# A mixture-of-experts block on one core: order of the last two experts, two-bank squares and half-tile stores in the last norm

## The diff under test

Loads and products of the last two experts (30 and 31) are put in another order: gate/up of 30, gate/up of 31, down of 30, down of 31. Expert 31's gathered product then needs no wait for 30's down product; 30's scatter comes between the two down products, and 31's transposed SwiGLU goes to its own buffer, actT_end. The end no longer has a scatter of expert 30 or a SwiGLU between the last gate/up and the last down product. In the last norm the banks of a token tile are allocated as one 1024-wide tensor, and one ScalarE instruction squares and sums both; the VectorE addition of the two halves goes away, and each tile's square root stands right behind its squares. The output is stored by four DMAs of 128 x 512 instead of two of 128 x 1024. (Context lines of the diff are cut.)

```diff
--- before.py
+++ after.py
@@ -45,6 +45,9 @@
...
 assert MIX_CHUNKS % MIX_RING == 0
+PIECES = [(e, m) for e in range(N_EXP - 2) for m in range(EXP_PIECES)]
+PIECES += [(e, m) for lo, hi in ((0, GU_PIECES), (GU_PIECES, EXP_PIECES)) for e in (N_EXP - 2, N_EXP - 1) for m in range(lo, hi)]
+PLACE = {em: q for q, em in enumerate(PIECES)}
 N_SLOTS = 10
@@ -180,7 +183,7 @@
...
         gfin_b = slot[END_SLOT][:, 0:D]
-        junk = slot[END_SLOT][:, D:D + 512]
+        junk = [slot[END_SLOT][:, D:2 * D], yo[:, 1, :]]
 
@@ -188,6 +191,7 @@
...
         hg = flat(GL)[:, 0:1024].rearrange("p (k i s) -> p k i s", k=KT, i=2)
+        actT_end = flat(GL)[:, 0:512].rearrange("p (j h s) -> p j h s", h=2, s=SLOTS)
         selWT = flat(GL)[:, 1024:1536].rearrange("p (i n) -> p i n", i=2)
@@ -208,8 +212,8 @@
...
         pj = [bank("pj0"), bank("pj1")]
-        ps = [bank("s0"), bank("s1")]
-        pt, po = bank("pt"), bank("po")
+        acc_pair = [ctx.enter_context(nc.psum_tensor(n, [P, 1024], F32)) for n in ("s", "pt")]
+        ps, (pt, po) = ([both[:, 0:512], both[:, 512:1024]] for both in acc_pair)
         ga, gb = bank("ga"), bank("gb")
@@ -260,8 +264,7 @@
...
 
-        sumsq3, sum3_ready, rms3, final_ready, out_stored = (
-            sem(n) for n in ("sumsq3", "sum3_ready", "rms3", "final_ready", "out_stored"))
+        sumsq3, rms3, final_ready, out_stored = (sem(n) for n in ("sumsq3", "rms3", "final_ready", "out_stored"))
 
@@ -326,7 +329,7 @@
...
                     sp.wait_ge(chunk_done, MIX_CHUNKS + 2 * USER_BEFORE[q] + 2)
-                (load_piece if q + 1 < ALL_PIECES else load_last_piece)(q // EXP_PIECES, q % EXP_PIECES, s)
+                (load_piece if q + 1 < ALL_PIECES else load_last_piece)(*PIECES[q], s)
             sp.wait_ge(flag_ready, 1)
@@ -338,9 +341,11 @@
...
             for t in range(TT):
-                sp.wait_ge(final_ready, 2 * t + 2)
-                sp.dma_start(out[0, t * P:(t + 1) * P, :], yo[:, t, :]).then_inc(out_stored, 16)
-            sp.wait_ge(out_stored, 16 * TT)
+                for h in range(2):
+                    sp.wait_ge(final_ready, 2 * t + h + 1)
+                    sp.dma_start(out[0, t * P:(t + 1) * P, h * 512:(h + 1) * 512],
+                                 yo[:, t, h * 512:(h + 1) * 512]).then_inc(out_stored, 16)
+            sp.wait_ge(out_stored, 16 * TT * 2)
 
@@ -580,9 +585,9 @@
...
 
-            def actT_copy(n):
+            def actT_copy(n, to=actT):
                 act.wait_ge(act_transposed, n + 1)
-                act.activation(actT, pj[0][:, :].rearrange("p (j h s) -> p j h s", h=2, s=SLOTS), ACT.Identity).then_inc(actT_ready, 1)
+                act.activation(to, pj[0][:, :].rearrange("p (j h s) -> p j h s", h=2, s=SLOTS), ACT.Identity).then_inc(actT_ready, 1)
 
@@ -594,7 +599,7 @@
...
             hg_copy(0)
-            for n in range(N_EXP):
+            for n in range(N_EXP - 1):
                 sigmoid_of(n)
@@ -603,10 +608,15 @@
...
                     selWT_copy(n // 2)
-                if n == N_EXP - 1:
-                    act.wait_ge(flag_ready, 1)
-                    over = act.value_load(flag_i[0:1, 0:1], min_val=0, max_val=1)
-                Y_copy(n)
+                if n < N_EXP - 2:
+                    Y_copy(n)
+            sigmoid_of(N_EXP - 1)
+            act.wait_ge(chunk_done, MIX_CHUNKS + ALL_CHUNKS - DN_CHUNKS)
+            act.activation(Y, gb[:, :], ACT.Identity).then_inc(y_ready, 1)
+            actT_copy(N_EXP - 1, actT_end)
+            act.wait_ge(flag_ready, 1)
+            over = act.value_load(flag_i[0:1, 0:1], min_val=0, max_val=1)
+            Y_copy(N_EXP - 1)
             with act.If(over > 0):
@@ -628,12 +638,8 @@
...
                 act.wait_ge(scattered, TT * N_EXP - 1 + t)
-                for h in range(2):
-                    act.activation(junk, acc[t][h][:, :], ACT.Square,
-                                   accum_out=stat[:, 40 + 2 * t + h:41 + 2 * t + h]).then_inc(sumsq3, 1)
-                    act.wait_ge(sumsq3, 2 * t + h + 1)
-            for t in range(TT):
-                act.wait_ge(sum3_ready, t + 1)
+                act.activation(junk[t], acc_pair[t][:, :], ACT.Square, accum_out=stat[:, 66 + t:67 + t]).then_inc(sumsq3, 1)
+                act.wait_ge(sumsq3, t + 1)
                 act.activation(stat[:, 64 + t:65 + t], stat[:, 66 + t:67 + t], ACT.Sqrt, scale=1.0 / D,
@@ -936,8 +942,8 @@
...
 
-            def glu_of(n):
-                dve.wait_ge(chunk_done, n * EXP_CHUNKS + (MIX_CHUNKS + GU_CHUNKS))
+            def glu_of(n, chunks=None):
+                dve.wait_ge(chunk_done, n * EXP_CHUNKS + (MIX_CHUNKS + GU_CHUNKS) if chunks is None else chunks)
                 v.tensor_scalar(gate, pj[0][:, :], LIMIT, None, ALU.min).then_inc(gate_ready, 1)
@@ -958,7 +964,7 @@
...
             for n in range(N_EXP):
-                glu_of(n)
+                glu_of(n, MIX_CHUNKS + ALL_CHUNKS - 2 * DN_CHUNKS if n == N_EXP - 1 else None)
                 if n == 0:
@@ -995,9 +1001,6 @@
...
             for t in range(TT):
-                dve.wait_ge(sumsq3, 2 * t + 2)
-                v.tensor_tensor(stat[:, 66 + t:67 + t], stat[:, 40 + 2 * t:41 + 2 * t], stat[:, 41 + 2 * t:42 + 2 * t],
-                                ALU.add).then_inc(sum3_ready, 1)
                 dve.wait_ge(rms3, t + 2)
@@ -1221,7 +1224,7 @@
...
 
-            def down(i, chunk_at):
+            def down(i, chunk_at, actT=actT):
                 mm(gb[:, :], onehot[:, i, :], bdn[:, :], start=True, stop=False)
@@ -1244,16 +1247,19 @@
...
             pe.wait_ge(bgu_split, 1)
-            for n in range(N_EXP):
+            def chunk_of(n, c):
+                q = PLACE[n, c // 2]
+                if c % 2 == 0:
+                    pe.wait_ge(loaded[SLOT_OF[q]], 16 * USES[q])
+                elif q == ALL_PIECES - 1:
+                    pe.wait_ge(end_loaded, 16)
+                return slot[SLOT_OF[q]][:, c % 2 * CHUNK:(c % 2 + 1) * CHUNK]
+
+            for n in range(N_EXP - 1):
                 p, i = divmod(n, 2)
...
                 def chunk_at(c):
-                    q = n * EXP_PIECES + c // 2
-                    if c % 2 == 0:
-                        pe.wait_ge(loaded[SLOT_OF[q]], 16 * USES[q])
-                    elif q == ALL_PIECES - 1:
-                        pe.wait_ge(end_loaded, 16)
-                    return slot[SLOT_OF[q]][:, c % 2 * CHUNK:(c % 2 + 1) * CHUNK]
+                    return chunk_of(n, c)
 
@@ -1283,12 +1289,25 @@
...
                     scatter(1 - i, 1, n == 1)
+                if n == N_EXP - 2:
+                    break
                 pe.wait_ge(actT_ready, n + 1)
...
                     add_residual((n - 20) // 2, n % 2)
+            pe.wait_ge(actT_ready, N_EXP - 1)
+            pe.wait_ge(selwt_ready, PAIRS)
+            gate_up(1, lambda c: chunk_of(N_EXP - 1, c))
+            down(0, lambda c: chunk_of(N_EXP - 2, c))
+            pe.wait_ge(act_ready, N_EXP)
+            transpose_act()
+            pe.wait_ge(y_ready, N_EXP - 1)
+            for t in range(TT):
+                scatter(0, t)
+            pe.wait_ge(actT_ready, N_EXP)
+            down(1, lambda c: chunk_of(N_EXP - 1, c), actT_end)
             over = pe.value_load(flag_i[0:1, 0:1], min_val=0, max_val=1)
```

## What the kernel has to compute

```python
def moe_ffn(h, w_router, b_router, w_gate_up, b_gate_up, w_down, b_down):
    ...
    for e in range(N_EXPERTS):                       # 32
        gu = t @ w_gate_up[e] + b_gate_up[e]         # 1024 x 2048
        gate = jnp.minimum(gu[:, :D_FF], SWIGLU_LIMIT)
        up = jnp.clip(gu[:, D_FF:], -SWIGLU_LIMIT, SWIGLU_LIMIT)
        glu = gate * jax.nn.sigmoid(SWIGLU_ALPHA * gate)
        y = ((up + 1.0) * glu) @ w_down[e] + b_down[e]   # 1024 x 1024
        out = out + combine[:, e:e + 1] * y
    return out.reshape(bsz, s, d)

def rmsnorm(x, g):
    y = xf * lax.rsqrt(jnp.mean(xf * xf, axis=-1, keepdims=True) + RMS_EPS)
    return (y * g.astype(jnp.float32)).astype(x.dtype)

    x = x + moe_ffn(rmsnorm(x, g_ffn), ...)
    return rmsnorm(x, g_final)
```

## Baseline

| | us |
|---|---|
| median of 3 executions | 1251.7 |
| lowest, highest | 1251.38, 1252.92 |
| span of the profiled execution | 1249.1 |

### Profiler output for the unedited kernel

One profiled execution on the slowest core, in us unless ns is written; L12 is line 12 of the kernel. 1 busy time (PEld: TensorE's weight loads), 2 busy tenths in 40 slices (PEclk: granted clock), 3 DMA queues, 4 the chain that ended last, 5 costly groups with the idle time before them and its releaser, 6 DMA issues.

```text
span 1249.1 us, 14760 instructions
## 1 busy us (share of the span) xinstructions
PE 1170.3 (94%) x6454; PEld 612.9 (49%) x6454; DVE 360.1 (29%) x623; ACT 254.1 (20%) x411; POOL 133.9 (11%) x80
## 2 busy tenths in 40 slices
PE   4989999999999999999999899999999999999986
PEld 4989899999633333433333333333333333333321
DVE  5885978654310101111010101121110101010101
ACT  3445656634210000100000000001000001000002
POOL 5433332564000000000000000000000000000000
PEclk9989899999999999999999999999999999999999
DMA  9844344458999999999999999999999999999993
GB/s 249 283 136 136 114 157 136 140 176 318 429 427 426 427 429 428 428 427 427 428 427 428 428 427 428 427 429 427 428 427 427 428 427 427 428 428 427 427 427 162
DMA packets 73642, 449.84 MB, mean 360 GB/s; under 512 B 6876, under 2 KB 47912, under 8 KB 48872
## 3 DMA queue, kind: packets, MB, share of 16 engines
q1 hardware_dynamic: 72920, 447.03, 87.5%
q0 software_dynamic: 656, 1.84, 0.6%
HBM read 447.80 MB, written 1.05 MB: 359 GB/s over the span
## 4 chain that ended last, share of the span: by engine, by line
PE 58%; DMA 35%; ACT 2%; DVE 2%; issue 1%; POOL 1%; SPq 0%; DVEq 0%; ACTq 0%
DMA slot<-in_w_gate_up 34%; PE pj L1208 16%; PE pj L1053 16%; PE gb L1232 12%; PE gb L1195 3%; PE pt L1239 2%; PE s L1239 2%; PE pj L1220 1%; PE ga L1195 1%; ACT w_hi L457 1%; DMA mix<-in_w_in 1%; PE gb L1225 1%; PE s L1095 1%; PE pj L1201 1%; DVE w_lo L674 1%
## 5 line engine op out<-in xcount | busy, mean ns | idle before, releaser
L1208 PE MATMUL pj<-slot,GL 128*64 128x512 f32 x2048 | 455.7, 597 | 34.7 <-DMA slot<-in_w_gate_up 34.6
L1208 PEld LDWEIGHTS pj<-slot,GL 128*64 128x64 f32 x2048 | 141.3, 137 | 332.6 <-issue 263.1
L941 DVE TENSOR_SCALAR V<-pj 128x512 f32<-128x512 f32 x32 | 22.1, 692 | 736.4 <-PE pj L1208 736.4
L1232 PE MATMUL gb<-slot,V 128*64 128x512 f32 x1024 | 226.8, 595 | 0.0
L1053 PE MATMUL pj<-hT_hi,w_hi 128*128 128x256 f32 x448 | 130.7, 292 | 14.8 <-DVE hT_lo L679 8.5
L1232 PEld LDWEIGHTS gb<-slot,V 128*64 128x64 f32 x1024 | 70.7, 137 | 135.8 <-issue 135.8
L392 POOL TENSOR_TENSOR w_lo<-mix,w_hi 128x1024 fp32r<-128x1024 f32 x40 | 111.8, 2796 | 171.4 <-ACT w_hi L457 171.4
L1053 PE MATMUL pj<-hT_hi,w_lo 128*128 128x256 f32 x448 | 128.2, 286 | 0.0
L1053 PE MATMUL pj<-hT_lo,w_hi 128*128 128x256 f32 x448 | 128.2, 286 | 0.0
L581 ACT ACTIVATE V<-V 128x512 f32<-128x512 f32 x32 | 20.2, 630 | 518.8 <-DVE V L941 518.8
L421 POOL DMA_DIRECT2D slot<-in_g_final x1 | 0.6, 579 | 913.2 <-PE pj L1208 913.2
(11 more groups left out here) (278 smaller groups left out, 1062.7 us busy)
## 6 DMA issues: line engine op xcount, KB each, us to landing
slot<-in_w_gate_up SPq DMA_DIRECT2D x128, 2048.0 KB, 41.3
slot<-in_w_down SPq DMA_DIRECT2D x63, 2048.0 KB, 43.0
mix<-in_w_in SPq DMA_DIRECT2D x28, 1024.0 KB, 6.1
mix<-in_w_lru_out SPq DMA_DIRECT2D x4, 1024.0 KB, 5.1
mix<-in_w_fox_out SPq DMA_DIRECT2D x4, 1024.0 KB, 5.6
mix<-in_w_o SPq DMA_DIRECT2D x4, 1024.0 KB, 5.0
slot<-in_w_down SPq DMA_DIRECT2D x2, 1024.0 KB, 45.1
x_sb<-in_x SPq DMA_DIRECT2D x2, 512.0 KB, 4.4
```

The source lines that it names most:

```text
L941: v.tensor_scalar(gate, pj[0][:, :], LIMIT, None, ALU.min).then_inc(gate_ready, 1)
L1208: last = mm(pj[q // 2][h:h + SLOTS, :], hg[:, c, i, :], w[:, q * 512:(q + 1) * 512], start=False, stop=(c == GU_CHUNKS - 1))
L1232: last = mm(gb[h:h + SLOTS, :], actT[:, f % 4, f // 4, :], w[:, a * D + q * 512:a * D + (q + 1) * 512], start=False, stop=(f == KT - 1))
```

## Expected

DMA queues were taken to set the pace until about 1221 us, then TensorE and the norm's chain. Savings of 1.5 us (experts), 2.0 (norm) and 0.4 (last store) sum to 3.9, giving 1247.8 us, range 1246.6 to 1249.1.

## Timing with the edit

New time over old: 0.9964, so close to no change.

| | median us | lowest to highest | executions |
|---|---|---|---|
| before | 1251.38 | 1249.38 to 1252.92 | 5 |
| changed | 1246.9 | 1245.32 to 1247.6 | 5 |

The ratio is 0.9964, 95% interval 0.9953 to 0.9975: 4.5 us faster, between 3.1 and 5.9. The span of the profiled execution went from 1249.1 to 1245.9 us, 3.2 us. The changed kernel's executions took 1.7 to 1.8 us longer than their spans, and the one that was profiled (1247.6) was its slowest; by the same distance the one profiled before would have taken about 1250.8 us, 0.6 under its median. So the difference of the spans is a little small, and within the interval of the ratio.

What follows compares the result with a forecast made beforehand.

Steps and rivals of the forecast that it cites:

- third term: Output stores at the kernel's end: a last store of half the size lands about 0.4 us sooner.
- That the transfers end when they did: Weight loads: order changes only among pieces of equal size, so transfers should end when they do now.
- The order of the experts: TensorE, experts 30 and 31: 2.4 us of waits taken off, 0.9 us given back for expert 30's scatter, 1.5 us saved.
- The strongest way to a slower kernel: Last down product: brief TensorE starvation lowers its clock, about 6 us lost, 1254 us; chance of slower 0.03.
- The norm: Last norm, first square to end of last scaling: about 4.8 us instead of 6.83, 2.0 us saved.

## Afterwards

### Why the prediction was right on the total, and wrong in its third term

The forecast was 1247.8 us, 3.9 less; measured were 1246.9 us and 4.5 less (3.1 to 5.9). The gain comes from two places that add up, each shown by a run of its own. With only the order of the last two experts changed the kernel took 0.9978 (0.9969 to 0.9987) of its time, 2.8 us less; with only the norm's squares changed 0.9986 (0.9977 to 0.9995), 1.8 us less; with both and the old stores 0.9958 (0.9944 to 0.9971). The half-tile stores add nothing that the executions show, and in the traces they take about 1 us away. That the forecast came within 0.6 us is in part luck. In the traces its three terms missed by +0.7 us (experts), +0.2 us (norm) and -1.6 us (stores: 0.4 us foreseen as a gain, 1.2 us lost), and these misses partly cancel; the spans of the two profiled executions differ by 3.2 us.

**That the transfers end when they did: right.** The last weight piece that TensorE had to wait for landed at 1221.15 us before and at 1221.13 us after. Agreement that close is chance, as from trace to trace this moves by about 1 us: with only the norm's squares changed it landed at 1222.09 us, with the new order and the stores shared by two engines at 1222.01 us.

**The order of the experts, 1.5 us foreseen: right mechanism, size off.** From the landing of that piece to the end of the last down product it is 16.0 us before and 13.85 us after, 2.2 us less. The main cause is the SwiGLU of expert 31: before, clamp, sigmoid and two products stood on VectorE and ScalarE from 1224.90 to 1227.90 us, 3.0 us between the last gate/up product and its transposes; after, they run under expert 30's down product. The term went wrong in its sum. It took off 2.0 us for TensorE's wait for the SwiGLU and 0.4 us for its wait for a weight piece, and gave back 0.9 us for expert 30's scatter, which now stands whole between the down products. But the 2.0 us were already what is left of 3.0 us with the first tile's scatter, 1.1 us, under it, so the scatter was counted twice. Right would have been the 3.0 us of the chain less about 0.9, or the 2.0 us of the wait with nothing given back. The 0.4 us should not have been taken off: that wait ends with the landing, and in the changed kernel 1.2 us of waiting for expert 30's second down piece stand in its place. TensorE was still ahead of the transfers there, and only the work behind their landing counts. The two errors, 0.9 us too little and 0.4 us too much, partly cancel.

**The clock.** In the kernel before it was granted at a mean of 0.79 in the window from 1190 to 1198 us, a part of it at 1.2 instead of 2.4 GHz, and 16 matmuls that take 3.65 us at 2.4 GHz took 5.35 us; in the changed kernel it held. A reader of the two traces could take this for the gain. It is not: with the order alone changed the clock fell in the same place with the same 5.35 us, and from there to the end of the last down product it was 43.2 us, as in the changed kernel, against 45.2 before. The kernel with both changes and the old stores, the fastest of all by its median, had its clock at 0.79 there too. The time lost to the slow clock came out of the slack ahead of the next piece. The strongest way to a slower kernel, a fall of the clock under the last down product, did not come: its 32 matmuls took 7.04 us as before. The Trainium skill, in "TensorE: Matmul & The Clock Gate", Part 1, says that throttled is the default state and that activity releases it; the traces agree in so far as the slow matmuls of the kernel before stand right behind a wait of 2.64 us, and the last down product of the changed kernel, with TensorE busy 12.81 of 13.00 us, ran at 1.00. But in the changed kernel a wait of 2.52 us at the place of that of 2.64 us left the clock at 1.00.

**The norm, 2.0 us foreseen: right.** First square to end of the last scaling went from 6.83 to 4.64 us. A two-bank square took 1.01 us and its accumulator read 0.19, against 0.58 to 0.60 and 0.19 for each of two one-bank squares, and with the root right behind its tile the first scaling started 1.7 us after the first square instead of 3.4. With the squares alone changed it was 4.65 us. With whole-tile stores, 0.2 to 0.5 us of this goes back behind it: in the two traces where the stores follow each other by 1.5 us they land in 2.9 to 3.5 us, in the two with 2.1 us between them in 2.6. That the closer spacing is the cause isn't shown.

**The last store, 0.4 us foreseen: wrong, in sign.** The step was that a store of half the size lands sooner; no row of the kernel before stood behind it. From the end of the last scaling to the end of the span it was 3.1 us before and 4.2 us after. Two things failed. First, size: with the last two of the four stores issued by ScalarE, where no issue stalled, stores of 256 KB landed in 2.6 to 2.8 us, and those of 512 KB in the kernel before in 2.6. The bulk of the bytes had moved 1.7 us behind the last scaling instead of 2.2, but almost single packets went on for another 0.6 us. The Trainium skill, in "DMA: Bandwidth & Descriptors", section "Anatomy of one DMA", puts about 2.0 us of a transfer down to fixed cost, most of it the confirmation that the last byte has landed; the section's rule, 2.0 us plus the bytes at 436 GB/s, is fitted on transfers issued by GpSimd and gives 3.2 us for 512 KB. The stores of the kernel before, issued by SyncE, took 2.6 us, and their bytes moved during about 1.3 us of it, so that the other part was about 1.3 us as well. Second, issue: the third of four stores from SyncE held it for 1.47 us, and the last store left 0.9 us late; the other 0.3 us of the 1.2 us lost is its landing, 2.9 us instead of 2.6. With the old stores put back, 3.3 us; with the last two of the four issued by ScalarE, no issue over 0.38 us and 3.2 us; with eight quarter-tile stores from SyncE, 0.55 us or more for each issue and 5.7 us. The same page of the Trainium skill, in "Rules for kernel authors", says that spreading transfers over issuing engines saves only the issue time; here that was 1.0 us. Each of these is one trace. Why the third issue was long, when a longer row of smaller stores had its long one at the second, stays open.

### What to carry to other kernels

Find the last load that the compute engine really waits for, and count what stands behind it: with an elementwise chain between two products there, let an independent product whose data has come run under it, and take as the gain the length of the chain, less what already ran under it and now has to stand elsewhere. A wait as the trace gives it is already net of the work under it. The wait for that load itself is slack, and taking it away gains nothing. At the very end, splitting a store in two gained nothing here, as 128, 256 and 512 KB all took 2.4 us or more to land, and it cost where one engine had to issue all of them; look at the issue durations and not only at the landing.

### What the runs showed that was not expected

An issue of a 256 KB store by SyncE took 0.34 us or 1.47 us, the latter as the third within 1.5 us; stores of 64 rows took longer to issue (0.55 to 1.04 us) than stores of 128 rows (0.34 to 0.45 us outside that stall). From 1242.0 to 1243.0 us the DMA engines moved 14 GB/s, and the long issue lasted until 1242.5; so in its last 0.5 us at least it did not wait for bytes that were moving. And the mean clock in the window from 1190 to 1198 us was 0.79 or 0.80 in five of seven traces and 1.00 in two, the changed kernel and the one with stores from two engines, behind waits of 2.52 and 2.48 us; it was lower behind waits of 2.37 to 2.80 us. The length of that one wait doesn't tell them apart.
